# Prompt attention of a hybrid decoder step: the steps taken in pairs

### Which function is being tuned?

```python
def nsa_local(qg, idx, qpos, ks_blk, vs_blk, kw, vw, kwpos):
    ...
    s = jnp.where(m[:, :, None], s, NEG)                     # selected blocks
    p = jax.nn.softmax(s.reshape(s.shape[:4] + (-1,)), axis=-1)
    o_s = jnp.einsum('bgjtn,bgtnd->btgjd', p.astype(vg.dtype), vg.reshape(B, NSA_KV, Tb, -1, NSA_DH))
    sw = jnp.einsum('btgjd,blgd->bgjtl', qf, kw.astype(jnp.float32))
    ...                                                      # sliding window
    pw = jax.nn.softmax(jnp.where(mw, sw, NEG), axis=-1)
    o_w = jnp.einsum('bgjtl,blgd->btgjd', pw.astype(vw.dtype), vw)
    return o_s, o_w

def nsa_merge(o_c, o_s, o_w, gates, w_out):
    B, T = gates.shape[:2]
    o = (gates[:, :, 0, :, None] * o_c.astype(jnp.float32)
         + gates[:, :, 1, :, None] * o_s.astype(jnp.float32)
         + gates[:, :, 2, :, None] * o_w.astype(jnp.float32))
    return o.reshape(B, T, NSA_Q).astype(w_out.dtype) @ w_out
```

### What does the change do?

The loops of the three engines go by pairs of steps (a unit) instead of single steps. TensorE does both scores of unit p, then the first turn of unit p - 2, the values of unit p - 3, and the second turn of unit p - 2. ScalarE and VectorE follow in the matching order. The sample group's work keeps its place by step number, with some numbers moved, and comes at the end of a pair.

```diff
 SOFTMAX_AT = 33
-TURNS_AT = (35, 36, 37)
-VALUES_AT = (38, 41, 44, 47, 50, 53)
+TURNS_AT = (35, 37, 39)
+VALUES_AT = (41, 43, 46, 48, 51, 53)
 JOIN_AT = 55
-LAG = 3
+LAG = 4
...
-            for s in range(steps + LAG + 1):
-                if s < steps:
-                    scores(s)
-                if 0 <= s - LAG < steps:
-                    turn(s - LAG)
-                if 2 <= s - LAG <= steps and (s - LAG) % 2 == 0:
-                    values((s - LAG) // 2 - 1)
...
+            for p in range(len(units) + 3):
+                if p < len(units):
+                    scores(2 * p), scores(2 * p + 1)
+                if 2 <= p < len(units) + 2:
+                    turn(2 * p - LAG)
+                if p >= 3:
+                    values(p - 3)
+                if 2 <= p < len(units) + 2:
+                    turn(2 * p + 1 - LAG)
+                for s in (2 * p, 2 * p + 1):
...
+                    if s in KEYS_AT:
+                        sample_keys(KEYS_AT.index(s))
...
+                if p >= len(units):
+                    if p == len(units):
                         pe.wait_ge(exped, 2 * steps)
                         pe.wait_ge(s_lo, 1)
-                    for kt in range(2 * (s - steps - 1), 2 * (s - steps)):
+                    for kt in range(*((0, 3), (3, 6), (6, 8))[p - len(units)]):
                         project(kt)
-            for kt in range(2 * LAG, KT):
-                project(kt)
...
         @block.scalar
-                if 0 <= s - LAG < steps:
-                    copy_t(s - LAG, 0)
-                    if (s - LAG) % 2 == 0:
-                        copy_t(s - LAG, 1)
-                if s < steps:
-                    exps(s)
-                if 3 <= s - LAG and (s - LAG) % 2 == 1:
-                    place((s - LAG - 3) // 2)
...
+                if 2 <= p < len(units) + 2:
+                    copy_t(2 * p - LAG, 0), copy_t(2 * p - LAG, 1)
+                if p < len(units):
+                    exps(2 * p)
+                if p >= 3:
+                    place(p - 3)
+                if 2 <= p < len(units) + 2:
+                    copy_t(2 * p + 1 - LAG, 0)
+                if p < len(units):
+                    exps(2 * p + 1)
...
         @block.vector
-                if s < steps:
-                    maxima(s)
-                if s >= 2 and s % 2 == 0 and s <= steps:
-                    factors(s // 2 - 1)
-                if 0 <= s - LAG < steps and (s - LAG) % 2 == 1:
-                    copy_t(s - LAG)
-                if 3 <= s - LAG and (s - LAG) % 2 == 1:
-                    rest((s - LAG - 3) // 2)
...
+                if p < len(units):
+                    maxima(2 * p), maxima(2 * p + 1)
+                if 1 <= p <= len(units):
+                    factors(p - 1)
+                if p >= 3:
+                    rest(p - 3)
+                if 2 <= p < len(units) + 2:
+                    copy_t(2 * p + 1 - LAG)
```

More of the change, by code:

```diff
@@ L2841, in project @@
                 proj.pe_first(pe, kt)
-            for s in range(steps + LAG + 1):
-                if s < steps:
-                    scores(s)
-                if 0 <= s - LAG < steps:
-                    turn(s - LAG)
-                if 2 <= s - LAG <= steps and (s - LAG) % 2 == 0:
-                    values((s - LAG) // 2 - 1)
[L2850 to L2863, removed]
+            for p in range(len(units) + 3):
[8 more added lines that the diff above has]
+                for s in (2 * p, 2 * p + 1):
+                    if s == 3:
+                        new_scores()
+                    if s in KEYS_AT:
+                        sample_keys(KEYS_AT.index(s))
+                    if s in TURNS_AT:
+                        sample_turns(TURNS_AT.index(s))
+                    if s == TURNS_AT[2]:
+                        sample_new_turns()
+                    if s in VALUES_AT:
+                        sample_values(VALUES_AT.index(s))
+                    if s == JOIN_AT + 2:
+                        sample_join()
+                if p >= len(units):
+                    if p == len(units):
                         pe.wait_ge(exped, 2 * steps)
                         pe.wait_ge(s_lo, 1)
-                    for kt in range(2 * (s - steps - 1), 2 * (s - steps)):
+                    for kt in range(*((0, 3), (3, 6), (6, 8))[p - len(units)]):
                         project(kt)
-            for kt in range(2 * LAG, KT):
-                project(kt)
             proj.pe_others(pe)
@@ L2923, in sample_place @@
                 ins.then_inc(s_hi, 1)
-            for s in range(steps + LAG + 2):
-                if 0 <= s - LAG < steps:
-                    copy_t(s - LAG, 0)
-                    if (s - LAG) % 2 == 0:
-                        copy_t(s - LAG, 1)
-                if s < steps:
-                    exps(s)
-                if 3 <= s - LAG and (s - LAG) % 2 == 1:
-                    place((s - LAG - 3) // 2)
[L2934 to L2947, removed]
+            for p in range(len(units) + 3):
+                if 2 <= p < len(units) + 2:
[8 more added lines that the diff above has]
+                    exps(2 * p + 1)
+                for s in (2 * p, 2 * p + 1):
+                    if s == SOFTMAX_AT:
+                        sample_exps()
+                    if s in TURNS_AT:
+                        sample_copies(TURNS_AT.index(s))
+                    if s == TURNS_AT[2]:
+                        sample_new_copy()
+                    if s == JOIN_AT:
+                        act.wait_ge(s_sliced, 12)
+                        w.lead(act, 0)
+                    if s == JOIN_AT + 2:
+                        sample_place()
+                        w.lead(act, 1)
+                    if s == JOIN_AT + 3:
+                        w.lead(act, 2)
             proj.act(act)
@@ L3041, in sample_rest @@
                 ins.then_inc(s_lo, 1)
-            for s in range(steps + LAG + 2):
-                if s < steps:
-                    maxima(s)
-                if s >= 2 and s % 2 == 0 and s <= steps:
-                    factors(s // 2 - 1)
-                if 0 <= s - LAG < steps and (s - LAG) % 2 == 1:
-                    copy_t(s - LAG)
-                if 3 <= s - LAG and (s - LAG) % 2 == 1:
-                    rest((s - LAG - 3) // 2)
[L3052 to L3069, removed]
+            for p in range(len(units) + 3):
+                if p < len(units):
[6 more added lines that the diff above has]
+                    copy_t(2 * p + 1 - LAG)
+                for s in (2 * p, 2 * p + 1):
+                    if s == 3:
+                        keep_new()
+                    if s in KEYS_AT and KEYS_AT.index(s) % 2:
+                        keep(KEYS_AT.index(s) // 2)
+                    if s == SOFTMAX_AT:
+                        sample_maxima()
+                    if s == TURNS_AT[0]:
+                        sample_factors()
+                    if s == JOIN_AT:
+                        sample_join()
+                    if s == JOIN_AT + 1:
+                        w.rest(dve, 0)
+                    if s == JOIN_AT + 2:
+                        sample_rest()
+                    if s == JOIN_AT + 3:
+                        w.rest(dve, 1)
+                    if s == JOIN_AT + 4:
+                        w.rest(dve, 2)
             proj.dve(dve, rests=True)
```

### What does the profiler show before the change?

One profiled execution on the slowest core, in us unless ns is written; L12 is line 12 of the kernel. 1 busy time (PEld: TensorE's weight loads), 2 busy tenths in 40 slices (PEclk: granted clock), 3 DMA queues, 4 the chain that ended last, 5 costly groups with the idle time before them and its releaser, 6 DMA issues. The chain is left out here.

```text
span 3183.4 us, 73792 instructions
## 1 busy us (share of the span) xinstructions
PE 2974.0 (93%) x30684; PEld 2776.5 (87%) x30684; DVE 1854.5 (58%) x3388; ACT 1315.4 (41%) x2334; POOL 76.5 (2%) x140
## 2 busy tenths in 40 slices
PE   6988889999999898699999989999989888999998
PEld 6975589999999788599999989999989755899997
DVE  5346657636577665676365767636543466576364
ACT  3235544324355333244243784423322355443242
POOL 0001100000000000000000000000000011000000
PEclk9999999999999899899999999999999999999999
DMA  7634414222322001333223223322366343142222
GB/s 206 206 121 146 134 47 170 84 97 83 95 80 81 25 2 53 115 110 138 95 87 85 96 67 101 139 99 93 84 164 213 120 146 121 60 165 77 101 85 74
DMA packets 151729, 339.33 MB, mean 107 GB/s; under 512 B 58628, under 2 KB 84868, under 8 KB 139028
## 3 DMA queue, kind: packets, MB, share of 16 engines
q1 hardware_dynamic: 142484, 295.90, 29.3%
q0 software_dynamic: 7424, 37.76, 3.4%
q10 hardware_dynamic: 1536, 1.60, 0.2%
HBM read 318.27 MB, written 32.12 MB: 110 GB/s over the span
## 5 line engine op out<-in xcount | busy, mean ns | idle before, releaser
L623 ACT ACTIVATE ffn_pre_sb<-all_ps 128x520 f32<-128x520 f32 x168 | 101.8, 606 | 563.3 <-DVE ffn_inner_lo_sb L705 289.4
L687 DVE SCALAR_TENSOR_TENSOR ffn_conv_sb<-ffn_pre_sb,ffn_conv_w_sb,ffn_conv_sb 128x512 f32<-128x512 f32 x176 | 132.3, 752 | 307.3 <-ACT ffn_conv_sb L625 307.3
L267 PE MATMUL all_ps<-all_x_hi_sb,all_first_hi_sb 128*128 128x260 f32 x1328 | 282.3, 294 | 28.6 <-DVE all_first_lo_sb L361 16.5
L542 PE MATMUL all_ps<-all_x_hi_sb,ffn_w_hi_sb 128*128 128x260 f32 x1408 | 283.0, 282 | 0.0
L542 PE MATMUL all_ps<-all_x_hi_sb,ffn_w_lo_sb 128*128 128x260 f32 x1408 | 282.9, 282 | 0.0
L542 PE MATMUL all_ps<-all_x_lo_sb,ffn_w_hi_sb 128*128 128x260 f32 x1408 | 281.8, 281 | 0.0
L267 PE MATMUL all_ps<-all_x_hi_sb,all_first_lo_sb 128*128 128x260 f32 x1328 | 268.3, 284 | 0.0
L267 PE MATMUL all_ps<-all_x_lo_sb,all_first_hi_sb 128*128 128x260 f32 x1328 | 267.9, 283 | 0.0
L542 PE MATMUL all_ps<-all_x_hi_sb,all_first_hi_sb 128*128 128x260 f32 x1280 | 258.1, 283 | 7.2 <-DVE all_first_lo_sb L662 4.0
L542 PE MATMUL all_ps<-all_x_hi_sb,all_first_lo_sb 128*128 128x260 f32 x1280 | 257.6, 283 | 0.0
L542 PE MATMUL all_ps<-all_x_lo_sb,all_first_hi_sb 128*128 128x260 f32 x1280 | 256.3, 281 | 0.0
(11 more groups left out here) (528 smaller groups left out, 6848.4 us busy)
## 6 DMA issues: line engine op xcount, KB each, us to landing
ffn_raw_sb<-ffn_w_in SPq DMA_DIRECT2D x44, 1024.0 KB, 4.8
all_first_raw_sb<-ffn_w_in SPq DMA_DIRECT2D x40, 1024.0 KB, 4.9
nsa_ring_sb<-sel_pages SPq DMA_DIRECT2D x152, 128.0 KB, 2.6
nsab_page_slot_sb<-cmp_pages SPq DMA_DIRECT2D x64, 256.0 KB
all_xn_t_sb<-cmp_pages SPq DMA_DIRECT2D x64, 256.0 KB, 3.8
all_first_raw_sb<-nsa_w_in SPq DMA_DIRECT2D x28, 512.0 KB, 4.0
all_first_raw_sb<-ffn_w_out SPq DMA_DIRECT2D x16, 768.0 KB, 4.2
ffn_raw_sb<-ffn_w_out SPq DMA_DIRECT2D x16, 768.0 KB, 4.2
```

Source lines behind the costliest of these rows:

```text
L267: mm = pe.matmul(out(h), w, x[:, h * H:(h + 1) * H], start=start and k == 0, stop=stop and k == 2)
L542: mm = pe.matmul(psf[:, bank + h, 0:H], wp[w[0]][:, w[1]:w[1] + P], xp[:, h * H:(h + 1) * H], start=start and k == 0, stop=stop and k == 2)
L623: act.activation(pre[:, s, vg, 2:2 + N].rearrange("p (h n) -> p h n", h=2), src, ACT.Copy)
L687: own.did(dve.scalar_tensor_tensor(y[:, 0:T], x[:, 1:1 + T], w[1], y[:, 0:T], ALU.mult, ALU.add))
```

### How fast was the old version?

| what | value |
|---|---|
| time, median of three | 3191.06 us |
| profiled execution, its time | 3185.03 us |
| its span | 3183.4 us |
| TensorE busy | 2974.0 us, 93% |
| VectorE busy | 1854.5 us, 58% |
| ScalarE busy | 1315.4 us, 41% |

### Did it help?

Run time went down by 1.2%.

| | before | after |
|---|---|---|
| time, median of four runs each | 3192.02 us (3190.76 to 3201.03) | 3156.37 us (3152.76 to 3157.73) |
| ratio after to before, 95% interval | | 0.9881 (0.986 to 0.9901) |
| profiled execution: span | 3183.4 us | 3151.1 us |
| first scores to first output projection, first stretch | 218.33 to 425.95, 207.6 us | 219.29 to 406.97, 187.7 us |

What follows compares the result with a forecast made beforehand. TensorE was taken to set the pace of two attention stretches; per stretch 22.7 us go, 18 us come and fill and drain cost about 1 us, so 4 us less each, 8 us in all: 3183 us, range 3166 to 3199 us.

Steps and rivals of the forecast that it cites:

- the sum for one stretch: Each attention stretch: 22.7 us of stops go, 18 us come, longer fill and drain cost about 1 us; 4 us less.
- 22.7 us go: TensorE's stops before turns in one stretch: 11.4 us for VectorE's scaling and 11.3 us for its copy would go.
- 18 us come: New TensorE waits for exponentials per stretch: 12, 9 and 5 us, with about 8 us filled by sample matmuls.
- 1 us for fill and drain: The longer fill and drain of each attention stretch would cost about 1 us.
- a new wait: A pair's second scores on TensorE wait for the previous pair's second exponentials, about 1.5 us per 512-column round trip.
- Sixteen stops of the first kind: Second scores waiting for exponentials: 12 us over eight 512-column round trips, and 1.1 us each, 9 us, for 384 columns.
- 8 us that the sample group's matmuls would fill: Sample matmuls falling behind long steps on TensorE would fill about 8 us of the new stops in a stretch.
- The smaller waits: First scores of a pair waiting too on TensorE: 0.3 us in 16 places, 5 us.
- No instruction is added or dropped; only the order moves: Claim about the whole change: same instructions in a new order; no size was given.
- The way to the other side: Strongest slower case: each stretch 5 us longer, about 3201 us; slower by over 0.2% had chance 0.22.
- sample matmuls behind short steps would fill nothing: Part of the slower case: sample matmuls moved behind short steps on TensorE no longer fill stops; no separate size.
- the stop on exponentials would be met in both halves of a round trip: Part of the slower case: TensorE's wait for exponentials comes in both halves of each round trip; no separate size.

### Why was the prediction wrong in its size?

The step that failed is the sum for one stretch: 22.7 us go, 18 us come, 1 us for fill and drain, so 4 us are left. The trace confirms the waits behind its two main terms, but the first was put too small and the second too large, and a third term, cheaper scores, was put at nothing. The stretch lost 18.0 us.

**The cause.** TensorE used to stop ahead of the turns, 22.7 us of idle time in the first attention stretch by the waits, because VectorE's scaling and its copy out of PSUM were asked for too soon after they could begin. The change gives each handoff about a step more. Those waits went to zero, others of about half the size came, and the kernel went from 3192.0 to 3156.4 us. It is the slack that does it, not that two scores stand together. With the lag raised from 3 to 4 alone, steps one by one, the kernel took 3178.1 us. With that lag and with the reads by ScalarE and VectorE that free the PSUM bank of the values (the products of probabilities and value rows) put earlier, still one by one, it took 3156.7 us, against 3156.4 us for the change itself, and about 3192 to 3195 us before in the same sets of runs.

**What goes.** The prediction said that the waits of the turns for scaling and copy, 22.7 us in each stretch, would go. They did. The size was too small, though. The waits count idle time only from the end that the profile gives the matmul before, and that end lies behind the moment when the next one could have started. The trace of the kernel before shows it on TensorE, with one scores step, a stopped short turn (L2750 at 275.21 and 276.20 us) and an unstopped one:

```profile
274.04 1.13 PE L2733 MATMUL all_ps<-nsa_kv_sb,nsa_q_rotated_sb 64*128 64x512 f32 x4
...
275.21 0.33 PE L2750 MATMUL all_ps<-all_consts_sb,all_x_plain_sb 128*128 128x128 f32 x1
276.20 0.33 PE L2750 MATMUL all_ps<-all_consts_sb,all_x_plain_sb 128*128 128x128 f32 x1 [0.66 <-DVE all_x_plain_sb L2987]
276.46 0.44 PE L2759 MATMUL all_ps<-all_xn_t_sb 128*64 128x128 f32 x4
...
279.11 0.44 PE L2750 MATMUL all_ps<-all_consts_sb,all_x_plain_sb 128*128 128x128 f32 x2
279.48 0.63 PE L2794 MATMUL all_ps<-nsa_ring_sb,all_first_plain_sb 128*32 128x512 f32 x3
```

The stopped turn shows 0.66 us idle, but takes 1.25 us from its start to the next start (275.21 to 276.46) where the unstopped one takes 0.37 us (279.11 to 279.48): 0.88 us lost. Counted so, and without the first 12 us of fill, the stops before were 28.7 us (turns 61.9 - 44.6 = 17.3 us beyond the unstopped, scores 11.4 us beyond). That is 6 us more than the sum had. The Trainium skill says in "Perfetto Trace Analysis", section "Identifying the Most-Contended Engine", that the busy share of matmuls is not a good measure of how close TensorE is to its roofline, because pipelined matmuls look smaller in the trace. No run here measures that distance; what this trace adds is that idle time beside pipelined matmuls is no exact measure either, 0.66 us shown for 0.88 us lost.

**What comes.** The prediction foresaw a new wait: the second scores of a pair need exponentials that ScalarE reaches only after the last turn and a copy. The mechanism was right: 1.39 us of idle time ahead of such a scores step, and 0.24 us ahead of the first of the pair, against 1.5 and 0.3 us foreseen. The size was too large: 18 us were foreseen, and the idle rows for exponentials show 10.8 us, fill left out. Sixteen stops of the first kind were foreseen, 21 us less 8 us that the sample group's matmuls would fill. Seven came, four of 1.39 us and, in the second half with 256 and 384 columns, three of 0.64 to 0.97 us where 1.1 us had been put, 8.0 us in all. Seven others did not stop at all, with sample matmuls in front of them. The smaller waits, put at 5 us, were 2.4 us, and one of 0.4 us came right after the fill. Counted from start to start as above, all stops after, those for other causes too, are about 15 us (scores 11.0 us, turns 3.4 us, values 0.3 us), 0.7 us of them for a load.

**What was not in the sum.** "No instruction is added or dropped; only the order moves" was true, and yet the scores became cheaper. Two scores of 512 columns take 2.20 us together, 2.34 us apart; with 384, 256 and 128 columns the pairs took 1.77, 1.34 and 0.99 us instead of 1.92, 1.48 and 1.07 us. Over eight units of each size that is 4.1 us in a stretch. Most of it is the change of shape between matmuls: in the new order TensorE changes four times in a unit between scores, turns and values, where it changed five times before, and a change costs about 0.1 us, 3.1 us for 32 units. The other 1 us is not explained. A small matmul of 128 rows between two scores made the pair 2.46 us long, the same one of 64 rows, the rows of the scores, 2.24 us. The Trainium skill states in "TensorEngine Tiling (Array Packing)", "Key Properties", that a change of the tiling mode drains TensorE, without a price. The trace agrees: 0.11 us to the next start behind the short mask matmuls that end a scores step when the shape stays, 0.21 us when it changes, and 0.11 against 0.20 us behind a turn's matmul.

**The sum, corrected.** 28.7 us go, about 15 us come, 4.1 us fall away as the scores get cheaper, and the sample matmuls take 0.5 us more: about 18 us for a stretch, where 4 us had been foreseen. The first stretch measured 18.0 us less, the second 17.2 us, and the span fell by 32.3 us.

**The way to the other side.** As the way to a slower kernel it was said that sample matmuls behind short steps would fill nothing and that the stop on exponentials would be met in both halves of a round trip (one long and one short unit). The first is true: such a round trip went from 11.85 to 12.60 us. But those behind long steps paid for it, 12.41 to 10.75 us. The second did not come: the long pairs of 512 columns did not stop once the fill was over, and those of 384 columns showed four waits of 0.21 to 0.42 us.

**Balance of pairs against single steps.** The two ways tie for different reasons. In pairs TensorE waits 10 to 11 us in a stretch for exponentials, fill left out, and saves 4.1 us on the scores. One by one with lag 4 and early reads it has 6.3 us of waits of turns, under 1 us for exponentials, fill left out, and pays for dearer scores. Where the orders do not fit, the gain is lost: with the second scores moved apart on TensorE alone, VectorE still in the order of pairs, the kernel took 3187.2 us, and the turns waited 16.3 us for VectorE again.

What stays open: how the early reads would do at the old lag of 3 (not run; the kernel before waits only 0.2 us for that bank), 7 us of the difference between the two kernels with the small matmul, and 1 us of the 4.1 us by which the scores got cheaper.

### What carries over to other kernels?

When a wait sits between engines that work in turn, first see whether one step more of lag removes it, and then look for the next buffer that the lag makes tight: here one line was worth 0.5%, and the earlier read of one PSUM bank another 0.7%. Price TensorE's stops from start to next start against an unstopped piece of the same kind, since idle rows show less. When the order moves on one engine, move it on those that feed it and read from it, or the slack is lost.

### What did the runs show of the hardware that was not expected?

A change of the matmuls' shape (rows by columns of the weights) cost about 0.1 us on TensorE, and it did so in either direction. Behind the same mask matmuls (64 rows, 128 columns) the next start came after 0.11 us when the next matmul had 64 rows, after 0.21 us when it had 128. Behind a turn's matmul (128 rows, 128 columns) it came after 0.11 us when the next had the same shape, and after 0.20 us when it had 64 rows, or 128 rows and 64 or 32 columns. A short matmul of 128 rows between two of 64 made a pair 0.22 us longer than one of 64 rows did.
